# Two items trade places between the second and the fourth expert group of a mixture-of-experts layer

### What does this kernel compute?

```python
D_MODEL = 1024
SEQ = 256
N_EXPERTS = 8
TOP_K = 2
D_EXPERT = 3584

def _swiglu(h, w1, w3, w2):
    return (jax.nn.silu(h @ w1) * (h @ w3)) @ w2

def _moe(h, router, w1, w3, w2):
    ...
    logits = (hf @ router).astype(jnp.float32)
    top_v, top_i = lax.top_k(logits, TOP_K)
    top_w = jax.nn.softmax(top_v, axis=-1)
    ...
    for e in range(N_EXPERTS):
        y = y + gates[:, e:e + 1] * _swiglu(hf, w1[e], w3[e], w2[e])
    return y.reshape(b, t, d)
```

### What does the change do?

`SLOT_PLACE` and two rows of `GROUPS` change. The second group now holds a 96-token and the 64-token item, in that order; the fourth holds a 32-token item first and then a 96-token item. First group, third group and loop keep their items. With the items the PSUM banks of the two groups are assigned anew, and the moment at which each part is transposed (`turn_after`).

```diff
-SLOT_PLACE = (0, 2, 6, 1, 7, 3, 5, 4)
+SLOT_PLACE = (0, 2, 5, 1, 7, 6, 3, 4)
...
 GROUPS = (one(0, MIDDLE, (0, 1), (2, 3), (4, 5), (6, 7), (6, 7)),
-          Group(1, (MIDDLE, SMALL), (0, 1, 1), (2, 3, 3), (4, 5, 4), (7, 2, 3), (2, 3, 4, 5), (0, 1), (2, 3, 2), 3),
+          Group(1, (MIDDLE, LOW), (0, 1, 6), (2, 3, 7), (4, 5, 4), (7, 2, 3), (2, 3, 4, 5), (0, 1, 2), (2, 3, 2), 3),
           Group(3, (LARGE, SMALL), (0, 1, 6, 6), (2, 3, 7, 7), (4, 5, 4, 5), (0, 1, 6, 7), (2, 3, 4, 5), (0, 1, 6, 5), (3, 3, 6, 2), 4),
-          Group(5, (MIDDLE, LOW), (2, 3, 6), (0, 1, 7), (4, 5, 4), (6, 7, 2), (0, 1, 4, 5), (2, 3, 4), (2, 3, 2), 3))
+          Group(5, (SMALL, MIDDLE), (3, 2, 3), (1, 0, 1), (4, 5, 4), (2, 6, 7), (0, 1, 4, 5), (2, 3), (2, 2, 3), 3))
```

### Where does the old version spend its time?

One profiled execution on the slowest core, in us unless ns is written; L12 is line 12 of the kernel. 1 busy time (PEld: TensorE's weight loads), 2 busy tenths in 40 slices (PEclk: granted clock), 3 DMA queues, 4 the chain that ended last, 5 costly groups with the idle time before them and its releaser, 6 DMA issues.

```text
span 2163.3 us, 35159 instructions
## 1 busy us (share of the span) xinstructions
PE 2076.8 (96%) x14822; PEld 1277.6 (59%) x14822; DVE 868.6 (40%) x1617; ACT 545.2 (25%) x998; POOL 88.2 (4%) x108
## 2 busy tenths in 40 slices
PE   6999999999999999998889999999999999999998
PEld 2566688888866663433333343334434877888887
DVE  4798533234543332032001210210021667666865
ACT  4214422224442420010000100100001234443454
POOL 0000000000000000000000000000500400001400
PEclk9999999999999999999999999999999999999999
DMA  9994332322212369999999999999997232335551
GB/s 387 359 359 184 100 95 95 100 89 96 83 39 104 155 248 372 356 385 400 420 412 409 394 412 373 405 402 417 413 407 291 99 107 78 118 134 178 194 195 58
DMA packets 160740, 536.71 MB, mean 248 GB/s; under 512 B 7120, under 2 KB 31824, under 8 KB 139728
## 3 DMA queue, kind: packets, MB, share of 16 engines
q1 hardware_dynamic: 160448, 534.08, 64.5%
q0 software_dynamic: 144, 0.52, 0.1%
HBM read 533.53 MB, written 1.05 MB: 247 GB/s over the span
## 4 chain that ended last, share of the span: by engine, by line
PE 83%; DVE 6%; DMA 5%; DVEq 3%; issue 1%; ACT 1%; SPq 1%; ACTq 0%; PEld 0%
PE psum L1520 16%; PE psum L1020 9%; PE psum L1027 8%; PE psum L1028 8%; PE psum L1029 8%; PE psum L1524 7%; PE psum L1545 7%; PE psum L1034 5%; DMA ring<-in_o_exp_w 3%; PE psum L1549 3%; PE psum L1035 3%; DVE region L2501 2%; DVEq L2504 2%; PE psum L1447 1%; DMA X<-in_o_exp_w 1%
## 5 line engine op out<-in xcount | busy, mean ns | idle before, releaser
L1027 PE MATMUL psum<-region_r 128*128 128x512 f32 (+1 forms) x880 | 334.0, 380 | 12.1 <-DVE region_r L2603 3.4
L1028 PE MATMUL psum<-region_r 128*128 128x512 f32 (+1 forms) x768 | 287.3, 374 | 0.0
L1029 PE MATMUL psum<-region_r 128*128 128x512 f32 x640 | 249.8, 390 | 0.0
L1027 PEld LDWEIGHTS psum<-region_r 128*128 128x128 f32 x880 | 166.3, 189 | 57.3 <-issue 25.0
L1034 PE MATMUL psum<-region_r 128*128 128x512 f32 x512 | 178.6, 394 | 2.2 <-DVE region L3145 2.2
L1028 PEld LDWEIGHTS psum<-region_r 128*128 128x128 f32 x768 | 145.6, 190 | 25.1
L1520 PE MATMUL psum<-ring,region 128*32 128x512 f32 (+1 forms) x1488 | 154.0, 546 | 1.7 <-DMA ring<-in_o_exp_w 1.7
L1520 PE MATMUL psum<-region 128*32 128x512 f32 (+1 forms) x1456 | 146.5, 532 | 0.0
L1035 PE MATMUL psum<-region_r 128*128 128x256 f32 x512 | 142.6, 279 | 0.0
L1029 PEld LDWEIGHTS psum<-region_r 128*128 128x128 f32 x640 | 120.6, 188 | 25.6
L2118 ACT ACTIVATE region<-psum 128x256 f32<-128x256 f32 (+2 forms) x56 | 24.8, 450 | 371.8 <-PE psum L1471 278.4
(11 more groups left out here) (411 smaller groups left out, 3002.6 us busy)
## 6 DMA issues: line engine op xcount, KB each, us to landing
ring<-in_o_exp_w SPq DMA_DIRECT2D x140, 1024.0 KB, 14.6
region<-in_o_exp_w SPq DMA_DIRECT2D x133, 1024.0 KB, 13.7
ring<-in_w_ada SPq DMA_DIRECT2D x24, 2048.0 KB, 10.9
H<-in_o_exp_w SPq DMA_DIRECT2D x43, 1024.0 KB, 13.7
ring<-in_w_ff SPq DMA_DIRECT2D x16, 2048.0 KB, 8.1
ring<-in_e_ffn_w SPq DMA_DIRECT2D x22, 1024.0 KB, 7.9
X<-in_o_exp_w SPq DMA_DIRECT2D x20, 1024.0 KB, 15.1
ring<-in_w_in SPq DMA_DIRECT2D x10, 2048.0 KB, 7.9
```

Source lines behind the costliest of these rows:

```text
L1027: pe.matmul(out, a_hi, b_hi, start=first, stop=False)
L1028: pe.matmul(out, a_hi, b_lo, start=False, stop=False)
L1029: mm = pe.matmul(out, a_lo, b_hi, start=False, stop=last)
```

### How fast was the old version?

| | |
|---|---|
| median of 3 runs | 2167.19 us (2166.9 to 2170.22) |
| profiled execution, device time | 2165.21 us |
| its span | 2163.3 us |
| PE busy | 2076.8 us, 96% of the span |
| PE idle in the second group | 20.0 us, in waits for transfers of up to 1.7 us |
| first group | 793 to 913 us |
| second, third, fourth group | to 1102.7, 1346.8 and 1545.5 us |
| loop | to 1669.6 us |

### Faster or slower?

New time over old: 1.0022, so close to no change.

The changed kernel takes 2172.41 us, the median of 13 runs (2169.01 to 2175.79); before, measured with it, takes 2167.19 (13 runs, 2165.11 to 2170.22). The ratio is 1.0022, with a 95% interval of 1.0014 to 1.003: slower by about a fifth of a per cent, 5.2 us.

A forecast was written before the change was run, and what follows sets the result against it. Matmuls and weight transfers were taken as two supply lines: weights bound the second group, matmuls the third and fourth. Fourth group's later end +2.9 and half clock +1.4 gave +4.3 us on 2167.2: 2171.5 us (+0.20%), range 2166 to 2175.5.

The forecast's parts named there:

- Second group: Second group: 200.8 us, PE busy throughout, ending 11.1 us later than before; stock shrinks by 5.6 halves without running out.
- Third group: Third group: loses a 1.71 us starting wait and 2.8 us of half clock; 239.6 us, ending 6.6 us later.
- The stock: Third group's end: full ring can't use the later start, so the same 9.6 halves are in stock, 6.6 us later.
- Fourth group: Fourth group: held by weight arrivals, its end 2.9 us later than before without half clock; about 25 us become waits.
- The last arrival: Fourth group: 75 halves must arrive, taking 192.2 us at 409 GB/s, the last at 1545.6.
- The tail of 2.8 us: Fourth group's end: PE finishes the last four MIDDLE halves 2.8 us behind the last arrival, at 1548.4.
- The half clock there: Last four MIDDLE halves before the loop: 2.8, 1.3 or 0 us as in three past stretches; mean 1.4 taken.
- PE's own work: Fourth group: PE alone would need 167.6 us, worked out from the second group's 169.7 us of busy time.
- What was costed at nothing: Fourth group's starting scatter and first w3 half, covered by SMALL halves, and no waits in the loop: no cost.
- the faster one: Rival: unheld transfers run at 418 GB/s, fourth group's arrivals 4.0 us sooner; -1.1 us, 2166.1; chance 0.15, 0.05 for sign.
- The one without half clock: Rival: no half clock on the fourth group's last four halves; +2.9 us, 2170.1; chance 0.25.
- the one with all of it and a short stock: Rival: full half clock, and third group ends with half a transfer less stock; +7.0 us, 2174.2; chance 0.2.

The follow-up runs named there:

- the kernel before with thin weights in its second group: Kernel before, each transfer of the second group cut to half its columns, PE's work unchanged, those two experts' results wrong: 2139.04 us (one run).
- The thin and reordered kernels: Here: kernel before, second group's transfers at half their columns, 2139.04 us; changed kernel, third group's SMALL item ahead of LARGE, 2169.78 us.
- the filled one: Changed kernel plus one unread 512-column matmul behind each SMALL half of the fourth group's last two w2 runs: 2169.84 us, ratio to before 1.0014.
- the kernel before with thin transfers in its fourth group: Kernel before, each transfer of the fourth group cut to half its columns, PE's work unchanged: 2169.43 us (one run; 2167.6 without, same chip).
- the reordered third group: Changed kernel with the third group's items the other way round, SMALL ahead of LARGE: 2169.78 us, ratio to before 1.0012.
- the reordered second: Kernel before with the second group's items the other way round, SMALL first, then MIDDLE, no trade of items: 2163.05 us, ratio 0.998.
- the version with MIDDLE first: Changed kernel with the fourth group's items the other way round, MIDDLE first, then SMALL: 2170.22 us, ratio to before 1.0011.
- the two kernels whose starved group got thin transfers: Transfers cut to half their columns: in the changed kernel's fourth group, 2139.66 us; in the second group of before, 2139.04 us (one run each).

### Why was the prediction right?

**Second group.** 200.8 us predicted, 200.6 in all three profiles, PE busy throughout. Taking the time from the fourth group of before, which had the same items, and exchanging scatter and gather was good to 0.2 us. The stock fell further than predicted, by 8 halves (from 12 landed to 4) and not by 5.6, since the transfers ran at 401 GB/s there, 2.61 us a half, and the prediction counted 2.56. Four were left, so PE still never waited for weights.

**Third group.** 239.6 predicted, 238.7 measured. The wait and the half clock at its start went; the kernel before with thin weights in its second group, which also begins the third in stock, has 239.4.

**The stock.** All rested on the step that the ring can't use the later start. Counted in the trace, the halves landed and unused at the third group's end are 9 before and 9 after, though the third group began with none before and with 4 after. At the end of the third group SP again issues once in the time of a LARGE half:

```profile
1316.62 0.33 SPq L934 DMA_DIRECT2D H<-in_o_exp_w  x1
1320.91 0.33 SPq L934 DMA_DIRECT2D region<-in_o_exp_w  x1
1325.21 0.39 SPq L934 DMA_DIRECT2D X<-in_o_exp_w  x1
```

One every 4.3 us, as before. The thin and reordered kernels bear it out from two sides: with thin weights in the second group of before the third begins with 6 halves in stock, and it too ends with 9; only when the work at the third group's end changed (SMALL before LARGE) did the stock there change (12).

**Fourth group.** The last arrival 192.2 us after the start: 192.1, 192.3 and, with the long gap, 193.9. The tail of 2.8 us: 3.1 in the two profiles where no half clock falls on it (the changed kernel's third and the filled one), which is the 2.8 and what 4 x 2.58 leaves out: the last matmuls' run-out (1.03 us recorded where they start each 0.86) and 0.04 us from the arrival to PE's start. The half clock there, 1.4 as a mean of three past cases: 0.5 and 1.4 us more than 3.1 in two profiles, nothing in the third, 0.6 on average. This term was about twice too large and was right in kind. PE's own work, 162.9 and not 167.6, was mis-sized by 4.7 us without effect, since PE wasn't the bound: the 169.7 us of the second group from which it was worked out held two stretches at half clock (some 2.7 us too much), and with thin weights that group takes 165.7. In the fourth group itself slow matmuls took the place of some waits: PE was idle for 21.4 us and not 25, and busy for 176.1 and not 168. The waits begin at the 37th half of the group; about the 40th was predicted. What was costed at nothing cost nothing: with thin weights the whole group has one wait, 0.7 us behind DVE. (The last four halves before the MIDDLE ones are the 287th to 290th; the prediction's 286th to 289th counts from nought.)

**Sum.** +4.3 predicted; +4.2 in the profiled execution, +5.2 between the medians (+3.0 to +6.5 by the interval). The mechanism held, but that +4.2 meets +4.3 so closely is luck: the third group was 1.0 us shorter than predicted, and the fourth 1.1 us longer, with its last weights 1.7 us later than predicted by the one long gap and its tail 0.6 shorter. The mean of the three profiles is +3.2. What the medians have beyond that no profile explains; the profile of before is a single one too, and the kernel before with thin transfers in its fourth group, which did not shorten it, took 757.3 us for the stretch and not 756.6. The forecast stood on the bound between "same" and "slower", and it came out on the slower side of it. Of the rivals, the faster one fell by the arrivals: the rate in the fourth group was 410 or 411 GB/s, not 418. The one without half clock is what one profile in three shows, and the one with all of it and a short stock none.

**Where did the gain of the trade go?** It fills 20 us of waits in the second group, and that is all real: PE has 36 us more to do there and takes 11 longer (some 5 more are what half clock and restarts had cost). Then the third group takes 5.5 back, since it starts with stock. The remaining 5.4 us reach the fourth group as lateness, which had to be repaid with 36 us less work. But its weights hadn't begun to come earlier: they need 192 us from a start that is 7.4 us later (2.0 of it scatter), and before the group had finished only 6 us behind its last weights. That slack of 6.1 us was all there was to win. The new tail keeps 3.6 of it and the long gap between arrivals 1.3, so the group became 1.2 us shorter: 5.4 - 1.2 = 4.2 us.

**What stays open.** Why the clock falls at one moment of a starved run and not at another, and with it whether the order in the fourth group (SMALL or MIDDLE first) is worth the 2 us by which the medians differ. Also the 494 to 498 us behind the mixture, which vary between executions of one program. A version that joins the reordered third group, freed of its two waits, to the reordered second was not tried.

### What carries over to other kernels?

Where two supply lines run side by side behind a finite ring, compare them stretch by stretch and count what is in stock at each border: work moved into a starved stretch fills its waits, but pays only if a later stretch, from which the work comes, isn't held by the other line within the few microseconds of slack that it has. Time that transfers lose against a full ring isn't given back, so a late start is passed on whole. The order of items within a starved group can matter as much as the trade: with the light item first, the second group of before handed over one half in stock and a full clock, and the kernel gained 0.2%, where the change studied cost 0.2%. It is no rule: in the fourth group of the changed kernel the same order gained nothing, because the last weights set the end there whichever item came last.

### What did the runs show of the hardware?

- The granted clock fell to half (0.50) in starved runs: three times in the kernel before, four, five and three times in the profiles of the changed one. In the kernel before and in the two repeats of the changed one no single wait in the mixture was over 1.7 us. In the first profile of the changed one, one fall of the four, at 1511 us, came right behind a wait of 3.0 us. In the two kernels whose starved group got thin transfers it never fell in the mixture. The Trainium skill, "TensorE: Matmul & The Clock Gate", section "HAM oscillation — how this bites in real kernels", puts such a fall down to one wait that outlasts the monitor's idle window; here it came, but for that one fall, among many short waits with work between them (at most 1.7 us each), and filling matmuls between the waits kept it away from where they stood (none of three profiles has a fall there, each of five without filling has at least one).
- The clock comes back late: work that is not starved at all pays for the waits before it, 3.0 us in the loop's gather and scatter of the version with MIDDLE first, where 0.50 lasts to 1554.6 us, six us behind the last starved half.
- Transfers from HBM ran at 400 to 411 GB/s over the whole second and fourth groups, with weights of full size, where the ring let them. The Trainium skill, "DMA: Bandwidth & Descriptors", section "Where 436 GB/s comes from", has about 358 GB/s as what binds there, and works it out as half of what one memory stack gives, the share of each of two cores. Only one core ran here, so the measurement decides for one core alone.
